# Two halves of a down projection as seven block products each, with GpSimd forming the weight sums

**Profiler page.** The page is one execution under the profiler, slowest core; times in us unless marked ns, Lnnn a source line. Parts: engine busy times, 40 slices in busy tenths (PEclk is TensorE's granted clock), DMA queues, the critical chain, the costliest instruction groups (busy, mean ns, idle before and its releaser), DMA issues.

```text
span 3600.4 us, 61053 instructions; the slowest of 8 cores (3580.2 to 3600.4 us)
## 1 busy us (share of the span) xinstructions
PE 3483.5 (97%) x20188; PEld 1742.7 (48%) x20188; DVE 2378.0 (66%) x2412; ACT 1544.0 (43%) x2384; POOL 323.0 (9%) x464
## 2 busy tenths in 40 slices
PE   6999999999989999999998999999999999999999
PEld 6555565656544444444443444444444444444444
DVE  5788888788876663666537888873234777775233
ACT  5576766877863321444324454430003333331001
POOL 1000000000011112222210000000000000000001
PEclk9999999999999999999999999999999999999999
DMA  8576665777776659776797777657754677656568
GB/s 263 126 162 148 140 139 134 160 159 162 159 187 210 202 173 312 237 236 235 267 233 241 233 252 260 219 176 235 211 187 156 240 236 238 228 174 224 175 222 280
DMA packets 466000, 741.20 MB, mean 206 GB/s; under 512 B 337936, under 2 KB 338320, under 8 KB 428192
## 3 DMA queue, kind: packets, MB, share of 16 engines
q1 hardware_dynamic: 423824, 518.57, 50.7%
q0 software_dynamic: 40720, 214.52, 17.8%
q10 hardware_dynamic: 1152, 4.19, 0.3%
HBM read 563.32 MB, written 94.18 MB: 183 GB/s over the span
## 4 chain that ended last, share of the span: by engine, by line
PE 75%; DVE 10%; DMA 9%; issue 4%; ACT 1%; SPq 1%; DVEq 0%; POOL 0%; ACTq 0%; POOLq 0%
PE ps L997 23%; PE ps L931 19%; PE ps L886 8%; PE ps L814 8%; DVE Pr L1465 6%; PE ps L857 5%; DMA wsh<-wfu_t 3%; PE ps L809 3%; PE ps L778 2%; PE ps L1007 2%; DMA WT<-W 2%; PE ps L756 2%; DMA mixs<-ost 2%; DVE W L1470 1%; DVE comb L1705 1%
## 5 line engine op out<-in xcount | busy, mean ns | idle before, releaser
L997 PE MATMUL ps<-u2T,comb 128*128 128x512 bf16 x2816 | 624.2, 380 | 9.9 <-ACT junk L1258 9.9
L1705 DVE TENSOR_TENSOR comb<-wsh,wsh 128x1024 bf16<-128x1024 f32 x440 | 520.4, 1217 | 85.5 <-DMA wsh<-wfg_t 32.1
L931 PE MATMUL ps<-wbf,aT 128*128 128x512 bf16 x2464 | 532.1, 379 | 0.0
L814 PE MATMUL ps<-uT,wbf 128*128 128x512 bf16 x2112 | 497.1, 380 | 1.9 <-ACT sg L1091 1.9
L997 PE MATMUL ps<-ysum,comb 128*128 128x512 bf16 x2112 | 474.2, 380 | 12.7 <-DVE ps L1721 12.4
L1386 DVE CAST wbf<-wst 128x2048 bf16<-128x2048 f32 x162 | 198.8, 1232 | 375.2 <-PE ps L931 295.5
L997 PEld LDWEIGHTS ps<-u2T,comb 128*128 128x128 bf16 x2816 | 275.8, 98 | 343.5 <-issue 12.3
L931 PEld LDWEIGHTS ps<-wbf,aT 128*128 128x128 bf16 x2464 | 241.1, 98 | 290.7
L1258 ACT ACTIVATE junk<-ps 128x512 bf16<-128x512 f32 x120 | 71.6, 597 | 664.5 <-DVE ost L1663 662.5
L1465 DVE TENSOR_TENSOR_SCAN Pr<-kp 128x2047 bf16<-128x2047 f32 (+15 forms) x128 | 309.9, 2421 | 49.1 <-ACT kp L1119 40.8
L997 PEld LDWEIGHTS ps<-ysum,comb 128*128 128x128 bf16 x2112 | 206.1, 98 | 266.7 <-issue 22.5
(11 more groups left out here) (156 smaller groups left out, 3962.3 us busy)
## 6 DMA issues: line engine op xcount, KB each, us to landing
wsh<-wfg_t SPq DMA_DIRECT2D x176, 512.0 KB, 7.0
wsh<-wfu_t SPq DMA_DIRECT2D x176, 512.0 KB, 7.0
wst<-wfd_t SPq DMA_DIRECT2D x88, 1024.0 KB, 6.3
wsh<-wg_t SPq DMA_DIRECT2D x112, 512.0 KB, 8.2
wst<-wqkv_t POOLq DMA_DIRECT2D x42, 1024.0 KB, 6.6
wst<-wo_t SPq DMA_DIRECT2D x32, 1024.0 KB, 11.3
xs<-x SPq DMA_DIRECT2D x16, 1024.0 KB, 12.0
mixs<-ost POOLq DMA_DIRECT2D x64, 256.0 KB, 12.2
```

The lines of the kernel that those rows point to most:

```text
L814: ins = e.matmul(out=bt, lhsT=w[:, k, :], rhs=uTs(k, tc * 512, (tc + 1) * 512), start=(k == 0), stop=(k == KC - 1))
L931: ins = e.matmul(out=banks[tb], lhsT=lhs, rhs=w[:, k * 512:(k + 1) * 512], start=(g == 0 and k == 0), stop=(g == ng - 1 and k == 3))
L997: ins = e.matmul(out=banks[bank], lhsT=w[:, k, :], rhs=YS[t][:, k, :], start=(t in (M5, M4) and k == 0), stop=(k == 7), skip_group_check=True)
L1705: e.tensor_tensor(out=flat(comb_tile(hf, q)), in0=flat(a), in1=flat(b), op=op).then_inc(s_cd, 1)
```

**Starting point.**

| | before |
|---|---|
| median of 3 executions | 3616.28 us (3600.19 to 3924.8) |
| profiled execution, its own time | 3601.96 us |
| its span, slowest core | 3600.4 us |
| TensorE matmul busy | 3483.5 us (97%) |
| VectorE busy | 2378.0 us (66%) |
| ScalarE busy | 1544.0 us (43%) |
| GpSimd busy | 323.0 us (9%) |
| DMA moved | 741.20 MB, mean 206 GB/s |

**Task.**

```python
D_MODEL, SEQ, D_FF = 2048, 2048, 5632      # x: (8, 2048, 2048) float32
mix = token_mixer(rms_norm(h, g0), ...)    # 8 stick-breaking and 8 forgetting heads of 128
h = h + rms_norm(mix, g1)
ff = swiglu(rms_norm(h, g2), w_gate, w_up, w_down)
h = h + rms_norm(ff, g3)

def swiglu(u, w_gate, w_up, w_down):
    return (jax.nn.silu(u @ w_gate) * (u @ w_up)) @ w_down
```

**Patch.** The activations of a half (1024 tokens by 5632) and the first 1024 columns of `w_down` are each seen as two by two blocks: 512 tokens, every other row block of 128, 512 columns. The product is made by seven block products of 22 row blocks by 4 token blocks each, where before there were eight. Five of the seven take a sum or difference of two activation blocks, made by VectorE in bf16 (`vector_sum`). Their results are put together in PSUM and in f32 tiles by VectorE and ScalarE (`vector_parts`, `scalar_down`). The seven sums, differences or copies of weight blocks are made once, by GpSimd from f32 to bf16, in 22 units spread over the steps of the stick-breaking heads; their loads and stores go by GpSimd's queue, to the DRAM tensor `Bs`. In the down projection they are loaded from there as bf16 on SyncE's queue, straight into the tiles that TensorE reads, without a cast. Columns 1024 to 2047 are made as before. The loads of the forget bias of the first two forgetting heads move from step 30 to step 180 of the heads.

```diff
+NK = FC // 2
+DG = (NK + 3) // 4
+NB7 = 7 * DG
+D5, D4, D3, D2, D1, D6, D7 = range(7)
+SUMMED = [D5, D2, D1, D6, D7]
+NS = 4
+UNIT_STEPS = 8
+UNIT_OPS = {3: (0,), 4: (1, 2), 5: (3,), 6: (4, 5), 7: (6,)}
...
+    Bs = nc.dram_tensor("Bs", [7, 128, NK, 512], BF16).ap()
...
+        ug = at("ug", M + 46, [128, 4, 512], F32)
+        uo = [at("uo0", M + 54, [128, 4, 512], BF16), at("uo1", M + 74, [128, 3, 512], BF16)]
+        Sg = [at(f"Sg{i}", 6.125 + 4 * i, [128, 4, 512], BF16) for i in range(NS)]
+        Tt = [[at(f"Tt{h}_{t}", k + 2 * t, [128, 512], F32) for t in range(4)] for h, k in enumerate((M + 56, 54.125))]
+        St = [[at(f"St{h}_{t}", k + 4 * t, [128, 4, 512], BF16) for t in range(2)] for h, k in enumerate((M + 56, 54.125))]
+        Dt = [[at(f"Dt{h}_{t}", k + 2 * t, [128, 512], F32) for t in range(4)] for h, k in enumerate((M + 64, 62.125))]
...
-            items += [wfd_t[i] for i in range(44)]
+            items += [None] * NB7 + [wfd_t[i] for i in range(22, 44)]
...
+        def out_tile(s, k):
+            if s < 2 or k >= 16:
+                return k % 8, k // 8
+            return [(k % 4, 1), (4 + k % 4, 0), (4 + k % 4, 1), (k % 4, 0)][k // 4]
...
+        def group_k(g):
+            return range(4 * g, min(4 * g + 4, NK))
...
+        def sum_step(n):
+            return DG * SUMMED[n // DG] + n % DG
...
+        def tensor_down(e, hf, jw):
+            s = 2 + hf
+            for i in range(7):
+                for g in range(DG):
+                    w = flat(bf_tile(jw))
+                    w_ready(e, jw)
+                    if i in SUMMED:
+                        n = DG * SUMMED.index(i) + g
+                        e.wait_ge(s_ss, sum_n(hf, n))
+                    for t in range(4):
+                        bank = banks[4 * (i % 2) + t]
+                        if g == 0:
+                            if i == D5:
+                                e.wait_ge(s_dv, dve_n(hf, NM // 2 - 1, (V_CG, V_CG, V_WG, V_WG)[t]))
+                                if t == 0:
+                                    e.wait_ge(s_ac, act_n(hf, NM // 2 - 1, A_G11))
+                            elif i == D4:
+                                if t == 0:
+                                    e.wait_ge(s_dv, dve_n(hf, NM // 2 - 1, V_A22))
+                            elif i == D3:
+                                e.wait_ge(s_ta, 4 * hf + t + 1)
+                            elif i == D2:
+                                e.wait_ge(s_td, 4 * hf + t + 1)
+                            elif i == D1:
+                                e.wait_ge(s_oq, 32 * s + t + 1)
+                            elif i == D6:
+                                e.wait_ge(s_oq, 32 * s + 4 + t + 1)
+                            else:
+                                e.wait_ge(s_dd, dd_n(hf, 1, t))
+                        for k in group_k(g):
+                            if i in SUMMED:
+                                lhs = sum_tile(hf, n)[:, k % 4, t * 128:(t + 1) * 128]
+                            elif i == D4:
+                                lhs = aT[:, 2 * k + 1, 512 + t * 128:512 + (t + 1) * 128]
+                            else:
+                                lhs = aT[:, 2 * k, t * 128:(t + 1) * 128]
+                            ins = e.matmul(out=bank, lhsT=lhs, rhs=w[:, k % 4 * 512:(k % 4 + 1) * 512],
+                                           start=(k == 0 and i in (D5, D4, D1, D6)), stop=(k == NK - 1),
+                                           skip_group_check=True)
+                    ins.then_inc(s_pg, 1)
+                    jw += 1
...
+        def scalar_down(e, hf):
+            s = 2 + hf
+            for t in range(4):
+                e.wait_ge(s_pg, pg_n(hf, D5, DG - 1))
+                e.activation(out=Tt[hf][t][:, :], in_=banks[t], func=AF.Copy).then_inc(s_ta, 1)
+            for t in range(4):
+                e.wait_ge(s_oe, 32 * s + t + 1)
+                e.activation(out=Dt[hf][t][:, :], in_=banks[t], func=AF.Copy).then_inc(s_da, 1)
+                scalar_square(e, s, t, banks[t])
+            for t in range(4):
+                e.wait_ge(s_dd, dd_n(hf, 0, t))
+                scalar_square(e, s, 4 + t, banks[4 + t])
+            for t in range(4):
+                e.wait_ge(s_dd, dd_n(hf, 2, t))
+                scalar_square(e, s, 8 + t, Dt[hf][t][:, :])
+            for t in range(4):
+                e.wait_ge(s_oe, 32 * s + 12 + t + 1)
+                scalar_square(e, s, 12 + t, banks[t])
...
+        def vector_sum(e, hf, n):
+            i, g = SUMMED[n // DG], n % DG
+            if n == 0:
+                e.wait_ge(s_cd, cd_n(5 * NM * (hf + 1)))
+                e.wait_ge(s_ca, ca_n(2 * NM * (hf + 1)))
+            elif n >= NS:
+                e.wait_ge(s_pg, NB7 * hf + sum_step(n - NS) + 1)
+            ks = group_k(g)
+            if i == D5:
+                e.wait_ge(s_dv, dve_n(hf, ks[-1], V_A22))
+            c, nk = 8 * g, len(ks)
+            a11, a12 = aT[:, c:c + 2 * nk:2, 0:512], aT[:, c + 1:c + 2 * nk:2, 0:512]
+            a21, a22 = aT[:, c:c + 2 * nk:2, 512:1024], aT[:, c + 1:c + 2 * nk:2, 512:1024]
+            a, b, op = {D5: (a11, a12, ALU.add), D2: (a21, a22, ALU.add), D1: (a11, a22, ALU.add),
+                        D6: (a21, a11, ALU.subtract), D7: (a12, a22, ALU.subtract)}[i]
+            e.tensor_tensor(out=sum_tile(hf, n)[:, 0:nk, :], in0=a, in1=b, op=op).then_inc(s_ss, 1)
...
+        def vector_parts(e, hf, i, t):
+            s = 2 + hf
+            T, Dd = Tt[hf][t][:, :], Dt[hf][t][:, :]
+            lo, hi = banks[t], banks[4 + t]
+            e.wait_ge(s_pg, pg_n(hf, i, DG - 1))
+            if i == D4:
+                e.wait_ge(s_ta, 4 * hf + t + 1)
+                e.tensor_tensor(out=T, in0=hi, in1=T, op=ALU.subtract).then_inc(s_td, 1)
+            elif i == D3:
+                vector_ost(e, s, t, lo)
+            elif i == D2:
+                vector_ost(e, s, 4 + t, hi)
+                e.wait_ge(s_da, 4 * hf + t + 1)
+                e.tensor_tensor(out=Dd, in0=Dd, in1=hi, op=ALU.subtract).then_inc(s_dd, 1)
+            elif i == D1:
+                e.wait_ge(s_td, 4 * hf + t + 1)
+                e.tensor_tensor(out=lo, in0=lo, in1=T, op=ALU.add).then_inc(s_du, 1)
+                e.wait_ge(s_du, 4 * hf + t + 1)
+                e.wait_ge(s_dd, dd_n(hf, 0, t))
+                e.tensor_tensor(out=Dd, in0=Dd, in1=lo, op=ALU.add).then_inc(s_dd, 1)
+            elif i == D6:
+                e.wait_ge(s_dd, dd_n(hf, 1, t))
+                e.tensor_tensor(out=Dd, in0=Dd, in1=hi, op=ALU.add).then_inc(s_dd, 1)
+                e.wait_ge(s_dd, dd_n(hf, 2, t))
+                vector_ost(e, s, 8 + t, Dd)
+            elif i == D7:
+                vector_ost(e, s, 12 + t, lo)
+        def vector_down(e, hf, jw):
+            made = NS
+            for i in range(7):
+                for g in range(DG):
+                    if made < len(SUMMED) * DG and sum_step(made - NS) + 1 == DG * i + g:
+                        vector_sum(e, hf, made)
+                        made += 1
+                    jw = vector_uses(e, jw)
+                    if i and g < 4:
+                        vector_parts(e, hf, i - 1, g)
+            assert made == len(SUMMED) * DG
+            for t in range(4):
+                vector_parts(e, hf, D7, t)
...
-                    vector_cast(e, JF[hf] + (q - NQ + LEAD) // 2)
+                    vector_sum(e, hf, (q - NQ + LEAD) // 2)
...
+                jw = vector_down(e, hf, jw)
...
+        def unit_src(u):
+            src = wfd_t.rearrange("(n g) p a b -> n g p a b", g=11)[0:2, u // 2, :, u % 2 * 2:u % 2 * 2 + 2, :]
+            return src.rearrange("n p a b -> p n (a b)")
+        def pool_unit_load(e, u):
+            if u == 0:
+                e.wait_ge(s_u, NB)
+                e.wait_ge(s_tp, 2 * NB)
+                e.wait_ge(s_stat, 3 * NB)
+            else:
+                e.wait_ge(s_up, 7 * u)
+            e.dma_start(out=flat(ug).rearrange("p (n c) -> p n c", n=2), in_=unit_src(u)).then_inc(s_ug, 16)
+        def pool_unit_sum(e, u, x):
+            b11, b21, b12, b22 = (ug[:, q, :] for q in range(4))
+            dst = uo[x // 4][:, x % 4, :]
+            if x == 0:
+                e.wait_ge(s_ug, 16 * (u + 1))
+                if u:
+                    e.wait_ge(s_us, 32 * u)
+            if x in (D5, D2):
+                e.tensor_copy(out=dst, in_=b22 if x == D5 else b11).then_inc(s_up, 1)
+            else:
+                a, b, op = {D4: (b21, b11, ALU.subtract), D3: (b12, b22, ALU.subtract), D1: (b11, b22, ALU.add),
+                            D6: (b11, b12, ALU.add), D7: (b21, b22, ALU.add)}[x]
+                e.tensor_tensor(out=dst, in0=a, in1=b, op=op).then_inc(s_up, 1)
+        def pool_unit_store(e, u):
+            e.wait_ge(s_up, 7 * u + 7)
+            for b, (x0, x1) in enumerate(((0, 4), (4, 7))):
```

(109 more changed lines are left out.)

96 lines of the change are left out of this document (56 added, 40 removed).

**Effect.** Run time went up by 2.8%.

The changed kernel is slower. Its executions took 3708.65, 3708.68, 3718.52 and 3699.28 us; the ratio to the kernel before is 1.0279, 95% interval 1.0219 to 1.0339. The profiled one took 3708.65 us, where before it was 3601.96 us: 106.7 us more. In some executions one die ran at a lower clock and took longer; the measured times from here on leave those executions out.

The account below looks back on a forecast made before the run. The prediction took TensorE to set the time in the down projections, and TensorE in turn with VectorE scans and transposing DMAs in the heads. 3601.96 - 38 + 3 + 14 gave about 3581 us; it forecast a 3588 us median, range 3560 to 3625.

Parts of the forecast that it names:

- The gain in the down projections: Down projections, held by TensorE: 176 fewer 128x512 products at 0.216 us save 38 us, all on the path.
- the hand-overs: Down projections, between block products: VectorE and ScalarE finishing output tiles was allowed 2 to 4 us of added time.
- the term for the stick-breaking heads: Stick-breaking heads: later transposes and slowed VectorE work were to give back 5 to 20 us of the gain.
- The way to the slower side: Heads: DMA traffic and GpSimd sums slow scans and transposes over a tenth, 60 us or more, ending about 3640 us.
- its sum of 3581 us: Whole kernel: 3601.96 - 38 + 3 + 14, about 3581 us for a run like the profiled one.
- room for 200 us of GpSimd work: Heads: 110 sums and 44 copies take up to about 200 us in roughly 490 us of nearly idle GpSimd.
- about 130 us of all DMA engines: Heads: moving 43 MB at 335 GB/s asks for about 130 us of all 16 DMA engines.
- a share of 9 tenths: Heads: the DMA engines' busy share goes from 6 to 7 tenths to about 9 tenths.

**Why the prediction was wrong.**

The forecast was 3588 us, range 3560 to 3625, with a chance of 0.91 for a change within 2%. The profiled execution took 3708.65 us, and the changed kernel is 2.8% slower.

**The gain in the down projections: right.** The forecast was 176 products fewer, 38 us, all on the path. The seven block products took 132.95 us in each half where the old way takes 152.03 us for as many columns, so 2 x 19.1 = 38.2 us. The 2 to 4 us set aside for the hand-overs did not come: TensorE ran through them.

**The step that failed is the term for the stick-breaking heads: "later transposes and slowed VectorE work give back some of the gain: 5 to 20 us".** The heads gave back about 141 us: their last scan started at 747.5 us instead of 606.9 us. Both mechanisms of that sentence were real, and each was mis-sized: slowed VectorE work alone cost 83 us, later transposes alone 60 us. The way to the slower side that the prediction named, 60 us or more and a time of about 3640 us, had the right causes at less than half of what they cost. By its own terms 60 us give 3602 - 38 + 60 = 3624 us; and the step from its sum of 3581 us to 3588 us has no term behind it. Neither is what made the forecast miss.

**The main cause is the GpSimd sums.** With the sums left in place and their transfers taken away, the kernel still took 3660.4 us, 83 us more than with no such work in the heads (3577.7 us). While GpSimd reads SBUF for a sum, a VectorE scan or product with two SBUF inputs stands still: a scan of 3.35 us took 7.03 us around three sums of 3.72 us in all. Scans and products grew from 309.9 + 92.8 = 402.7 us to 499.8 us in the changed kernel, and to 502.2 us with the sums alone. Before the change these already made up 46.5% of the chain of waits there, and of the 99 us that they grew by with the sums alone 83 us reached the end. When the sums were replaced by memsets of 1.28 us, about what a sum takes that nothing holds up, which read nothing, the kernel took 3576 us and the scans were as before. The prediction looked for room for 200 us of GpSimd work and found it, because GpSimd was nearly idle. It gave the slowing of VectorE a share of 5 to 20 us that it took from no row. It asked what GpSimd had to spare, and did not price whose reads it would hold up.

**The second cause is the transfers.** With sums of 8 columns but all transfers, the kernel took 3637 us, 60 us more than with no such work. The forecast had about 130 us of all DMA engines, and a share of 9 tenths; the profile showed 0.93 in that kernel, and 0.81 in the changed one, whose heads are longer. The step from there to the time was missed: the heads hang on a transpose for each block of 128 rows, and from 0.64 to 0.93 its median landing went from 3.6 to 5.8 us, and the transposes' share of the chain from 7.0% to about 27%. With sums of 8 columns and the stores left out of the heads too, the kernel took 3610 us, 3 us above the kernel before on the same chip. With GpSimd's waits for the loads cut from 232 to 43 us by making the sums of 8 columns later, and all transfers kept, it took 3644 us, 37 us above, where the same sums made earlier were 36 us above. So it is in the main the transfers themselves, not the queue that issues them.

**The sum.** 83 us for the sums and 60 us for the transfers are 143 us; together they cost 3708.7 - 3577.7 = 131 us, so they overlap by some 12 us. A row that waits for a transpose may hide some of a slow scan; that is argued, not shown. The kernels compared here differ a little at the end of the heads (those without transfers make four stores there at once, and with no unit work the last scan started 13 us later than before the change). So the parts are good to some 10 us, an estimate. The 3637 us rest on one execution, but the kernel with the same transfers and later small sums, in three executions, lies as far above the kernel before; its executions spread over 36 us. That both are costs does not hang on that. That the sums cost more is borne out by the heads themselves: on average over the eight cores the last scan started 81 us later with the sums alone than with no unit work, and 58 us later with the transfers alone.

TensorE's clock went with its idle time. The granted clock in 90 to 700 us was on average 0.99 of its upper level, 2.4 GHz, before the change and 0.91 after; TensorE was idle there for 30 us before and 118 us after. In the kernel with memsets it was idle for 37 us, at 0.97. That the clock followed the loss and did not cause it is likely, since TensorE has only about 12% of the chain of waits there after the change, but no run separates the two.

**What to carry to other kernels.**

An idle GpSimd is not free where VectorE runs operations with two SBUF inputs, or casts, on the chain of waits: as an upper bound, price each GpSimd operation that reads SBUF as if VectorE did it, and put such work in a stage where VectorE has room. Here the bound is 110 x 1.26 + 44 x 0.60 = 165 us, an estimate from the shortest sum and copy; VectorE's scans and products grew by 99 us with the sums alone. And a stage that waits for a short DMA for each row has less DMA room than its mean share shows: look at the time to landing of that DMA, not at bytes per second. A saving of 38 us can't pay for preparation that adds 131 us to another stage, even if each engine seems to have room for it.

**What the runs showed of the hardware.**

- Two-input VectorE work and GpSimd reads exclude each other whole, in both directions: a scan grew by just the length of the sums within it (3.35 to 7.03 us), and a GpSimd copy of 0.60 us took 3.93 us because a scan was running. GpSimd's 128x512 sum took 2.01 us on average here, against a least of 1.26 us for the same form in the kernel before, in a stage with no scans.
- VectorE's casts, which have one SBUF input, were held too. Of the 27 casts of 128x2048 in the heads of the changed kernel eleven took 2.28 us or more, one of them 4.08 us; the others, and all of them before the change, took 1.2 to 1.3 us. The cast at 272.92 us took 2.28 us while GpSimd's sums ran until 274.13 us. With so few casts this cost little beside the scans.
- Bf16 products with two SBUF inputs are held as well as f32 scans: 92.8 us of them became 141.4 us with the sums in place and the transfers taken away.
- GpSimd memsets for 188.7 us beside the same scans cost them nothing: 312.7 us of scans, against 312.1 us with no unit work.
- A GpSimd sum of 8 columns still took 0.56 us on average, against a least of 1.25 us for 512 columns, so cutting sums into small pieces would not make them cheap.
